# Alternating the sample products of an up-projection with those of one quad, scaling the gate weights on another engine, and asking for transfers at other points

**Trace summary.** One profiled execution on the slowest core, in us unless ns is written; L12 is line 12 of the kernel. 1 busy time (PEld: TensorE's weight loads), 2 busy tenths in 40 slices (PEclk: granted clock), 3 DMA queues, 4 the chain that ended last, 5 costly groups with the idle time before them and its releaser, 6 DMA issues.

```text
span 1059.1 us, 18931 instructions; the slowest of 8 cores (1051.9 to 1059.1 us)
## 1 busy us (share of the span) xinstructions
PE 1011.7 (96%) x5533; PEld 485.1 (46%) x5533; DVE 735.4 (69%) x1173; ACT 529.5 (50%) x1061; POOL 489.8 (46%) x637
## 2 busy tenths in 40 slices
PE   5899999999999999999999999999999799999995
PEld 1344564445444446444444445555444244444442
DVE  4777869676445555544988788888888486666665
ACT  3678688764223232222666667777665022222224
POOL 2435647573445533421543454654439434334443
PEclk9999999999999999999999999999999899999998
DMA  9962263569998978929981315931274936574432
GB/s 178 208 153 99 73 192 126 122 113 179 250 229 256 252 164 176 245 47 225 183 177 41 70 41 99 172 81 41 87 166 155 221 95 180 139 201 131 112 85 70
DMA packets 78915, 154.51 MB, mean 146 GB/s; under 512 B 40032, under 2 KB 46560, under 8 KB 75104
## 3 DMA queue, kind: packets, MB, share of 16 engines
q1 hardware_dynamic: 69168, 115.49, 37.5%
q0 software_dynamic: 9648, 37.82, 22.5%
HBM read 129.46 MB, written 50.90 MB: 170 GB/s over the span
## 4 chain that ended last, share of the span: by engine, by line
PE 68%; DMA 9%; issue 7%; POOL 6%; DVE 6%; ACT 3%; SPq 1%; DVEq 0%; POOLq 0%; ACTq 0%
PE bank L4283 26%; PE bank L3879 9%; PE bank L4597 7%; PE bank L4571 5%; PE bank L3961 4%; DMA d_ob<-arena 4%; PE bank L4279 2%; DVE arena L4784 2%; PE bank L4578 1%; DMA arena<-w_fq 1%; DMA arena<-d_x 1%; DMA arena<-w_pp 1%; POOL arena L4426 1%; DMA arena<-c_late 1%; PE bank L4592 1%
## 5 line engine op out<-in xcount | busy, mean ns | idle before, releaser
L4283 PE MATMUL bank<-arena 128*128 128x512 bf16 x1408 | 307.8, 379 | 1.1 <-DMA arena<-d_x 0.9
L4283 PEld LDWEIGHTS bank<-arena 128*128 128x128 bf16 x1408 | 136.7, 98 | 162.5 <-issue 2.0
L4426 POOL TENSOR_TENSOR arena<-arena 128x512 bf16<-128x512 f32 x88 | 113.1, 1285 | 149.9 <-ACT arena L4293 149.9
L4309 ACT ACTIVATE arena<-bank,arena 128x512 f32<-128x512 f32 x176 | 135.5, 775 | 71.1 <-PE bank L4283 70.1
L4342 DVE SCALAR_TENSOR_TENSOR arena<-bank,arena 128x511 f32<-128x511 f32 x176 | 131.0, 745 | 45.1 <-ACT arena L4311 45.1
L3879 PE MATMUL bank<-arena 128*128 128x512 bf16 (+1 forms) x768 | 137.6, 339 | 1.2 <-DMA arena<-d_xn 1.2
L4349 DVE SCALAR_TENSOR_TENSOR arena<-bank,arena 128x510 f32<-128x510 f32 x176 | 127.8, 740 | 0.0
L4597 PE MATMUL bank<-arena 128*128 128x512 bf16 x539 | 119.7, 379 | 0.9 <-DVE arena L4784 0.2
L3879 PEld LDWEIGHTS bank<-arena 128*128 128x128 bf16 x768 | 66.8, 98 | 68.7 <-issue 1.6
L4597 PEld LDWEIGHTS bank<-arena 128*128 128x128 bf16 x539 | 52.3, 98 | 65.8 <-issue 3.7
L4977 POOL TENSOR_TENSOR arena<-arena 128x512 f32<-128x512 f32 x30 | 37.9, 1266 | 78.1 <-DVE arena L4796 78.1
(11 more groups left out here) (1554 smaller groups left out, 1690.5 us busy)
## 6 DMA issues: line engine op xcount, KB each, us to landing
arena<-w_up POOLq DMA_DIRECT2D x22, 512.0 KB, 11.2
d_g<-arena SPq DMA_DIRECT2D x20, 512.0 KB, 2.9
arena<-d_g SPq DMA_DIRECT2D x20, 512.0 KB, 10.1
arena<-w_in POOLq DMA_DIRECT2D x8, 1024.0 KB, 21.8
arena<-xp SPq DMA_DIRECT2D x16, 512.0 KB, 10.0
d_h<-arena SPq DMA_DIRECT2D x16, 512.0 KB, 6.8
arena<-d_h SPq DMA_DIRECT2D x16, 512.0 KB, 5.7
y_p<-arena SPq DMA_DIRECT2D x15, 512.0 KB, 3.9
```

Source lines behind the costliest of these rows:

```text
L4283: r = e.matmul(b, wv[:, k, a * P:(a + 1) * P], x2v[q % 2][:, k, :], start=k == 0, stop=k == 7)
L4309: e.activation(out=y[:, a * 512:(a + 1) * 512], in_=b, func=AF.Identity, scale=cwc(2, c), bias=cbc(c))
L4426: e.tensor_tensor(out=r_g[t4 % 2][:, (j % 4) * 512:(j % 4 + 1) * 512], in0=y[:, 0:512], in1=y[:, 512:1024], op=ALU.mult).then_inc(pool_g, 1)
```

**Timings so far.**

- time, median of 3 (lowest, highest): 1060.35 us (1058.24, 1063.19)
- the profiled execution: 1060.61 us; span of its slowest core 1059.1 us
- spans of the 8 cores: 1051.9 to 1059.1 us
- mean granted TensorE clock: 0.989 to 0.992
- busy: PE, DVE, ACT, POOL: 1011.7, 735.4, 529.5, 489.8 us
- up pass of quad 2: about 647.5 to 744 us
- busy in 647.5 to 744 us: PE, DVE, ACT: 96.5, 82.7, 74.7 us
- last product of the up pass ends: about 815.6 us

**Reference program.**

```python
def conv_ffn(xn, w_up, conv_w, conv_b, w_down, conv_state):
    h = xn @ w_up                                  # (B, T, 2*2816)
    hp = concatenate([conv_state, h], axis=1)
    y = conv_b + hp[:, 0:T] * conv_w[0] + hp[:, 1:1+T] * conv_w[1] + hp[:, 2:2+T] * conv_w[2]
    a, b = split(y, 2, axis=-1)
    return (gelu(a) * b) @ w_down, hp[:, T:]

# h = x + mix, from the recurrent branch and the chunked gating branch before it
ff, conv_new = conv_ffn(rmsnorm(h, norm_ffn_w), w_up, conv_w, conv_b, w_down, s_conv)
h = h + ff
h = h + sigmoid(rmsnorm(h, norm_ple_w) @ w_ple_gate) * (p @ w_ple_proj)
y = rmsnorm(h, final_norm_w)
```

**Change tried.** In quad 2 each 512-column product is followed by the 128-column product of the sample tile with the same weights, and both banks are waited for ahead of the step. The eight scalings of w_gate move from GpSimd's up pass to VectorE's down pass, behind the first cast. w_proj and the first two tiles of p are asked for in step 20 of quad 3, the third tile of p behind the up pass. SyncE issues the first transpose ahead of the loads of rows 2, 3 and 4, and waits for it to land ahead of row 3. The buffers y_h, y_pt and the rest are laid out in another order, which these earlier transfers need.

```diff
-    y_h, y_hb, y_ht = M.ring(D, F32, 5), M.ring(D, BF16, 2), M.ring(D, BF16, 3)
-    y_h = [y_h[k] for k in (3, 0, 1, 2, 4)]
-    y_tg, y_pt, y_st = M.ring(512, F32, 3), M.ring(256, BF16, 3), M.ring(8, F32, 8)
+    y_h, y_pt = M.ring(D, F32, 2), M.ring(256, BF16, 3)
+    y_pt = [y_pt[k] for k in (1, 2, 0)]
+    y_st = M.ring(8, F32, 8)
+    y_h += M.ring(D, F32, 3)
+    y_h = [y_h[k] for k in (2, 0, 1, 3, 4)]
+    y_hb, y_ht, y_tg = M.ring(D, BF16, 2), M.ring(D, BF16, 3), M.ring(512, F32, 3)
...
     def pe_up_pass(e):
...
-            for a in (0, 1) + (("s",) if q == 2 else ()):
-                n = UN[q, j, a]
-                if n >= 8:
-                    e.wait_ge(dve_up, n - 7)
-                    e.wait_ge(act_up, n - 7)
-                elif n:
-                    e.wait_ge(*U_FIRST[n])
-                b = ps[u_bank(n)]
-                if a == "s":
-                    for h in range(2):
-                        for k in range(8):
-                            r = e.matmul(b[:, h * P:(h + 1) * P], wv[:, k, h * P:(h + 1) * P], x2sv[:, k, :],
-                                         start=k == 0, stop=k == 7)
-                else:
-                    for k in range(8):
-                        r = e.matmul(b, wv[:, k, a * P:(a + 1) * P], x2v[q % 2][:, k, :], start=k == 0, stop=k == 7)
-                r.then_inc(pe_up, 1)
+            for a in (0, 1):
+                for n in (UN[q, j, a],) + ((UN[q, j, "s"],) if q == 2 and a == 0 else ()):
+                    if n >= 8:
+                        e.wait_ge(dve_up, n - 7)
+                        e.wait_ge(act_up, n - 7)
+                    elif n:
+                        e.wait_ge(*U_FIRST[n])
+                b = ps[u_bank(UN[q, j, a])]
+                for k in range(8):
+                    r = e.matmul(b, wv[:, k, a * P:(a + 1) * P], x2v[q % 2][:, k, :], start=k == 0, stop=k == 7)
+                    if q == 2:
+
+                        if k == 7:
+                            r.then_inc(pe_up, 1)
+                        r = e.matmul(ps[u_bank(UN[q, j, "s"])][:, a * P:(a + 1) * P], wv[:, k, a * P:(a + 1) * P],
+                                     x2sv[:, k, :], start=k == 0, stop=k == 7)
+                if q < 2 or q == 3 or a == 1:
+                    r.then_inc(pe_up, 1)
...
     def pool_up_pass(e):
...
-            if q == 3 and j >= 14:
-                k = j - 14
-                if k == 0:
-                    e.wait_ge(*w_value(44))
-                e.tensor_scalar(out=w_gate_v[:, k, :], in0=w_gate_v[:, k, :], scalar1=nwc(k), scalar2=None,
-                                op0=ALU.mult).then_inc(pool_gw, 1)
+            if (q, j) == (3, 20):
+                e.wait_ge(pe_up, UN[3, 19, 1] + 1)
+                load_w(45, w_proj_v, w_pp)
+                for n in range(2):
+                    load_pt(e, n)
...
         e.wait_ge(pe_up, UN[3, NJ - 1, 1] + 1)
-        load_w(45, w_proj_v, w_pp)
+        load_pt(e, 2)
...
     # pe_down, first gate
-                    e.wait_ge(pool_gw, 8)
-                    e.wait_ge(dve_gw, 1)
+                    e.wait_ge(dve_gw, 9)
...
     # dve_down
         cast(0)
+        e.wait_ge(*w_value(44))
+        for k in range(8):
+            e.tensor_scalar(out=w_gate_v[:, k, :], in0=w_gate_v[:, k, :], scalar1=nwc(k), scalar2=None,
+                            op0=ALU.mult).then_inc(dve_gw, 1)
         e.wait_ge(*w_value(45))
         e.tensor_scalar(out=w_proj, in0=w_proj, scalar1=0.5, scalar2=None, op0=ALU.mult).then_inc(dve_gw, 1)
...
     # pool_down
-        e.wait_ge(pool_g, len(UP))
-        for n in range(3):
-            load_pt(n)
...
     # sp_down
+        transpose(0)
         load_h(e, 2)
+        e.wait_ge(ld_ht[0], LD_HT + 16)
         load_h(e, 3)
-        transpose(0)
         load_h(e, 4)
```

More of the change, by code:

```diff
@@ L4257, in s_part, with load_pt @@
         return ps[u_bank(n)][:, a * P:(a + 1) * P].rearrange("p (s l) -> p s l", l=LS)[:, :, lo:hi]
+    TL = [(u, i) for u in ("s", 0, 1, 2, 3) for i in range(TILES[u])]
+    def load_pt(e, n):
+        u, i = TL[n]
+        e.dma_start(out=y_pt[n % 3], in_=r2(psT if u == "s" else ppT[u * 4 + i])).then_inc(ld_pt[n % 3], 16)
     def pe_up_pass(e):
@@ L4494, in sp_up_pass @@
                 e.dma_start(out=o_cp, in_=r_tl[1]).then_inc(st_o[1], 16)
-    TL = [(u, i) for u in ("s", 0, 1, 2, 3) for i in range(TILES[u])]
     H_STORE = {s[1:]: n for s, n in RN.items()}
@@ L4961, in pool_down @@
     def pool_down(e):
-        def load_pt(n):
-            u, i = TL[n]
-            e.dma_start(out=y_pt[n % 3], in_=r2(psT if u == "s" else ppT[u * 4 + i])).then_inc(ld_pt[n % 3], 16)
         def rstd(n):
@@ L4979, in gated @@
             if m + 3 < NT:
-                load_pt(m + 3)
+                load_pt(e, m + 3)
         def end(m):
```

**Outcome.** The edit saved 1.1% of the run time.

The changed kernel takes 1048.12 us (median of 4 runs, 1046.72 to 1051.58) against 1060.35 us before (median of 3, 1058.24 to 1063.19); the ratio is 0.9887, with a 95% interval of 0.9845 to 0.9929.

What follows compares the result with a forecast made beforehand. The prediction took TensorE to set the pace: 1060.35 us less 10.4 (wait and slow products before the down pass's gates) and 0.5 (alternation) gave 1049.5, taken as 1050 us, with 1046 to 1056 holding it 8 times in 10.

Steps and rivals of the forecast that it cites:

- The alternation: Up pass, quad 2: sample products in turn with the 512-column ones give back 0.03 us a step, counted as 0.5 us.
- the place and the size: Most of the gain lies between the passes, 10.4 us together, for a forecast of 1050 us.
- the wait and the slow products behind it: Before and at the first gate: TensorE's 7.7 us wait and 2.7 us lost in slow products nearly all go.
- what the move of the scaling was for: Gate scaling leaves GpSimd for VectorE ahead of the first gate, there about 2.8 us, from 827 to 830.
- mending w_proj alone would not do: Before the first gate: the first transpose, landing after 13.0 us near 841.7, also had to be mended.
- 30 ns a switch between column lengths and banks: Strongest way to be slower: TensorE's 704 switches in quad 2 cost 21 us, giving 1071 us; slower by over 0.5%: 0.05.
- VectorE had room: Between the passes: eight scalings, about 2.8 us, end in time; VectorE's later work still starts some 8 us earlier.

**Why the prediction was right, and which step of it was wrong.**

**The main cause.** The gain comes from the move of the gate scaling off GpSimd, the engine that asks for w_proj. Before, GpSimd multiplied eight pieces of the gate weights (2.85 us each) in the last steps of the up pass, fell behind TensorE, and asked for w_proj only 13.3 us after TensorE's first product of the down pass. w_proj landed 12.6 us later, VectorE scaled it, and TensorE waited 7.7 us for that ahead of the first gate on the slowest core, then ran at a granted clock of 0.50 (the 1.2 GHz level) for the next 4.4 us. With the scaling on VectorE, and w_proj's request and SyncE's order back at their old places, GpSimd asked 4.8 us after that product, no core showed a wait at the gate, the down pass took 232.8 to 233.0 us on all eight cores against 240.2 to 245.0, and the kernel took 1048.2 us, a ratio of 0.9893 (0.9871 to 0.9914), against 0.9887 for the full change. The alternation, which that kernel still had, is worth nothing (below). The new buffer layout, which it had too, was not measured by itself. Two kernels that have it and differ in the scaling alone, both with w_proj's request at its old place and the transpose first, show the same cause: with the scaling on VectorE no core waited and the kernel took 1049.2 us (ratio 0.9871), with it on GpSimd every core waited and it took 1055.7 us (ratio 0.9937).

**Right: the place and the size.** It put the gain into the wait and the slow products behind it, 10.4 us by the profile of one core, and forecast 1050 us; 1048.12 was measured. That 10.4 us is the difference of the down passes on that core (243.4 to 232.8, 10.6). The eight cores lost between 7.4 and 12.1 us there, and the ratio gives some 12 us for the whole kernel. The forecast was near partly by luck: it rests on one core, on another (core 4, 240.5 to 232.9 us) the difference is 7.6, and the starts of the up pass scatter by several us, so the 2 us between forecast and measurement are not assigned to a cause.

**Wrong: what the move of the scaling was for.** The prediction took the earlier request for w_proj as the mend, and the move of the scaling as 2.8 us of work that VectorE had to fit in. It did not say that the scaling was what held the request back. With the scaling moved and the request at its old place in the program, it was made 4.8 us after the first down product, where it had been 13.3.

**Wrong: "mending w_proj alone would not do".** The prediction took the 13.0 us landing of the first transpose for a second limit that had to be mended by itself. Before, the transpose was indeed as late as w_proj, and on core 4 the gate waited for it 1.7 us beyond the end of w_proj's scaling at 835.77:

```profile
837.51 3.57 PE L4571 MATMUL bank<-arena 128*128 128x512 bf16 x8 [4.94 <-DMA arena<-arena]
```

But it was not an independent limit. With only SyncE's order put back the transpose landed 7.8 us after issue on the slowest core and TensorE waited 0.67 us there (1049.8 us in all). With w_proj's request at its old place in the program too, and GpSimd free, it landed in 6.1 us. Before, w_proj was asked for within 1 us of the transpose, the first tiles of p right behind it, and all were in flight together; in these two kernels w_proj had been asked for 10 and 7 us ahead of it. The landing time of one transfer among others was read as its own.

**The parts are not additive.** With the scaling and w_proj's request both put back and the transpose still first, every core waited 2.6 to 4.7 us for w_proj, which landed in 7.5 to 9.6 us. So the new order on SyncE is worth about 5 us when w_proj is late (the longest down pass goes from 245.0 to 240.2 us), and 0 to 0.9 us when it isn't. The earlier point of w_proj, with the scaling still on GpSimd but two of its eight pieces behind the request, also gets nearly all: 1048.0 us (ratio 0.9890), with at most 1.21 us of wait, released by GpSimd's last piece. With the scaling moved, the earlier point adds nothing (ratio 0.9871 without it, 0.9887 with it). Either way of getting w_proj asked for within 5 us of the first down product is nearly enough by itself.

**Mis-sized: the alternation.** It was counted at 0.5 us and is worth 0.0: the up pass takes 323.55 us with it and 323.54 to 323.55 us without. The step before already ran without a gap, 4.34 us for its 32 products, and a step with the two kinds in turn takes the same. The 0.03 us a step came of the assumption that a 128-column product takes exactly a quarter of a 512-column one; sixteen take 0.89 us and not 0.86, in either order. The way in which the time might have been worse, 30 ns a switch between column lengths and banks, was a figure from no row, and did not come: a switch costs nothing that the trace shows.

**Right: VectorE had room.** The eight scalings took 3.25 us there (2.8 were estimated), and w_proj's behind them ended 3.6 us before TensorE came to the first gate. The prediction let VectorE's later work start some 8 us earlier; its own figures (842.3 us before, 830.7 with the change) give 11.6, and counted from the first down product it was 11.2.

**What to carry to other kernels.**

When a transfer lands late, look first at when it was asked for, and at what kept the asking engine: here compute of 2.85 us a piece on the queue that issues it. Two late landings side by side need not be two limits: here the transpose, which took 9.7 to 13.3 us beside w_proj's transfer, took 3.8 to 7.8 once that was asked for 7 to 10 us ahead of it. Measure the parts of such a fix one by one and in pairs, since more than one of them may give nearly the whole gain alone.

**What the runs showed of the hardware.**

- GpSimd's scaling of a 128x1024 BF16 piece took 2.84 us in the up pass, but 5.36 and 6.29 us where VectorE's 3.08 us operations on two SBUF operands ran beside it (the kernel with the scaling put back on GpSimd and w_proj early). The Trainium skill, "SBUF — State Buffer", section "🔬 SBUF: two separate sides", says that such a VectorE operation and a GpSimd operation that reads SBUF take one port pair in turn: whichever starts first has it for its whole length, and the other is blocked. For GpSimd's side the trace agrees: the piece that began 0.44 us behind such an operation ended 2.7 us after it, about the length of a piece. For VectorE's side it does not: in the kernel before, VectorE's operation began while GpSimd's piece of 820.74 to 823.58 us was running and still took its 3.08 us, and only GpSimd's next operation, 1.27 us elsewhere, was longer:

```profile
821.96 3.08 DVE L4806 TENSOR_TENSOR arena<-arena 128x5632 bf16<-128x5632 bf16 x1
...
823.55 2.62 POOL L4426 TENSOR_TENSOR arena<-arena 128x512 bf16<-128x512 f32 x1
```

- After waits of 0.67, 1.21, 2.63 and 2.79 us TensorE's next eight products took 1.89 us; after waits of 2.69 and 3.37 us on other cores they took 2.69 and 3.37; after waits of 4.34 us and more they took 3.29 to 3.57, so the loss does not grow with the wait. In the kernel before, the down pass was longer by the wait and 1.6 to 3.1 us more. On its slowest core the granted clock was 0.50 for 4.42 us behind the wait and 0.79 for the next 2.54, which by estimate costs 2.7 us (4.42 x 0.50 + 2.54 x 0.21); 2.9 were measured.
- A DMA transpose of one 128x1024 BF16 tile landed in 3.1 to 3.8 us with no row load ahead of it, in 3.8 to 7.8 us behind two row loads, and in 9.7 to 13.3 us over the cores before, behind two row loads and with w_proj's transfer beside it.
